# Down product of the last but one expert ahead of the last expert's gate and up, and rank products of earlier tiles ahead of the wait for the last choice

### Which function is being tuned?

```python
p_group = softmax(x2 @ w_rg + b_rg);  g_val, g_idx = top_k(p_group, 1)
e_val, e_loc = top_k(softmax(expert logits of that group), 2)
gates = g_val * e_val / sum(e_val)
# each expert, on the rows that chose it:
hdn = silu(xb @ w_gate[e]) * (xb @ w_up[e])
y   = hdn @ w_down[e]
x   = layer_norm(alpha * x + sum of gates * y)
```

### Which lines change?

TensorE and ScalarE finish expert 30 (its down product, and the emptying of that product's bank) before they begin gate and up of expert 31; so far the down product of 30 stood inside the step of 31. VectorE and the queues of the loads keep their order. In the ranks, the products with tiles chosen earlier stand ahead of the wait for the last chosen tile, and the counts of all tokens per expert, which only feed a flag for experts with more than 64 rows, move behind the first search for rows.

```diff
 # ScalarE
-            for e in range(NE):
+            for e in range(NE - 1):
                 q = e // 2 + 1
                 step(e // 6, e % 6, ((e - 1) // 6, (e - 1) % 6) if e else None, (q // 3, q % 3) if e % 2 and q < NPAIR else None)
-            output(NE // 6, NE % 6 - 1)
+            for e in range(NE - 2, NE):
+                output(e // 6, e % 6)
+                if e + 1 < NE:
+                    step((e + 1) // 6, (e + 1) % 6, None, None)
...
 # VectorE
-            dve.wait_ge(ro_rank, 3 * layer + j + 1)
+            dve.wait_ge(ro_rank, 4 * layer + j + 1)
...
+            dve.wait_ge(ro_rank, 4 * layer + 4)
             link(V_.tensor_reduce(GT[0:1, 3:4], bank[RK_BANKS[2]][0:1, NE:2 * NE], AX.X, ALU.max))
...
 # TensorE
         def ranks(layer, j):
-            pe.wait_ge(ro_hot, 3 * layer + j + 1)
             out, (_, n) = bank[RK_BANKS[j]], TILES[STEPS[j]]
+            if j > 0:
+                pe.wait_ge(ro_hot, 3 * layer + j)
             for q in range(j):
                 rows = TILES[STEPS[q]][1]
                 mm(out[0:n, 0:NE], ONE[0:rows, 0:n], HOT[0:rows, STEPS[q], :], start=q == 0, stop=False)
-            last = mm(out[0:n, 0:NE], TRI[0:n, 0:n], HOT[0:n, STEPS[j], :], start=j == 0, stop=True)
-            if j == 2:
-                for q in range(3):
-                    rows = TILES[STEPS[q]][1]
-                    last = mm(out[0:1, NE:2 * NE], ONE[0:rows, 0:1], HOT[0:rows, STEPS[q], :], start=q == 0, stop=q == 2)
+            pe.wait_ge(ro_hot, 3 * layer + j + 1)
+            mm(out[0:n, 0:NE], TRI[0:n, 0:n], HOT[0:n, STEPS[j], :], start=j == 0, stop=True).then_inc(ro_rank, 1)
+
+        def counts(layer):
+            out = bank[RK_BANKS[2]]
+            for q in range(3):
+                rows = TILES[STEPS[q]][1]
+                last = mm(out[0:1, NE:2 * NE], ONE[0:rows, 0:1], HOT[0:rows, STEPS[q], :], start=q == 0, stop=q == 2)
             last.then_inc(ro_rank, 1)
...
-            for q in range(2):
-                find_rows(q)
+            find_rows(0)
+            counts(layer)
+            find_rows(1)
             gathered(0)
             step(0, 0, None)
             output(0, 0)
-            for e in range(1, NE):
+            for e in range(1, NE - 1):
                 step(e // 6, e % 6, ((e - 1) // 6, (e - 1) % 6) if e > 1 else None)
-            output(NE // 6, NE % 6 - 1)
+            for e in range(NE - 2, NE):
+                output(e // 6, e % 6)
+                if e + 1 < NE:
+                    step((e + 1) // 6, (e + 1) % 6, None)
```

### What does the profiler show before the change?

How to read it: one execution, slowest core, us unless ns; L and a number is a source line. 1 busy time by engine, 2 the same in 40 slices (tenths; PEclk the granted TensorE clock), 3 DMA queues, 4 the chain that set the end, 5 groups by cost and what they waited for, 6 DMA issues and landing times.

```text
span 1491.9 us, 14846 instructions
## 1 busy us (share of the span) xinstructions
PE 1287.9 (86%) x5760; PEld 584.5 (39%) x5760; DVE 328.2 (22%) x1086; ACT 259.9 (17%) x569; POOL 120.1 (8%) x167
## 2 busy tenths in 40 slices
PE   7999999689988998898884998769988989889892
PEld 5756544433323332333223775433333323323230
DVE  0153225522111111111004222431111111111004
ACT  1123340121111111111113000111111111111113
POOL 3101110100000100000001000100100010000001
PEclk9999799779999999999996999769999999999996
DMA  8840534939999999999998344349999999999983
GB/s 212 220 170 21 170 99 173 415 139 421 417 421 420 420 422 420 421 420 417 422 361 303 147 169 171 137 158 373 422 421 420 421 419 421 420 420 421 420 351 100
DMA packets 94940, 474.29 MB, mean 318 GB/s; under 512 B 16147, under 2 KB 21827, under 8 KB 78484
## 3 DMA queue, kind: packets, MB, share of 16 engines
q1 hardware_dynamic: 82700, 456.65, 76.1%
q0 software_dynamic: 11104, 13.80, 3.6%
q10 hardware_dynamic: 1064, 2.86, 0.7%
HBM read 474.85 MB, written 22.52 MB: 333 GB/s over the span
## 4 chain that ended last, share of the span: by engine, by line
PE 41%; DMA 37%; SPq 7%; issue 7%; DVE 5%; POOL 2%; ACT 1%; ACTq 0%; POOLq 0%; DVEq 0%
DMA mem<-w_exp_up 34%; PE bank L1577 9%; PE bank L1574 7%; SPq L406 7%; PE bank L1696 6%; PE bank L1589 4%; PE bank L1458 4%; PE bank L1270 4%; ACT mem L648 1%; PE bank L1421 1%; PE bank L1528 1%; DVE mem L1220 1%; DMA mem<-y_rows 1%; PE bank L1340 1%; PE bank L1358 1%
## 5 line engine op out<-in xcount | busy, mean ns | idle before, releaser
L1577 PE MATMUL bank<-mem 128*64 128x512 f32 x1024 | 497.5, 643 | 86.5 <-DMA mem<-w_exp_up 86.5
L1574 PE MATMUL bank<-mem 128*64 128x512 f32 x1024 | 507.4, 645 | 4.2 <-ACT mem L648 3.0
L1577 PEld LDWEIGHTS bank<-mem 128*64 128x64 f32 x1024 | 145.4, 147 | 349.6 <-issue 221.6
L648 ACT COPY mem<-bank 64x512 f32<-64x512 f32 (+7 forms) x351 | 169.8, 503 | 568.8 <-PE bank L1589 194.5
L1589 PE MATMUL bank<-mem 128*64 128x512 f32 x1024 | 241.9, 605 | 2.1 <-DVE mem L1192 2.1
L1187 DVE TENSOR_TENSOR mem<-mem,bank 64x512 f32<-64x512 f32 x64 | 44.3, 692 | 612.8 <-ACT mem L651 612.8
L1574 PEld LDWEIGHTS bank<-mem 128*64 128x64 f32 x1024 | 141.5, 147 | 78.4 <-issue 70.6
L1270 PE MATMUL bank<-mem 128*128 128x128 f32 (+4 forms) x790 | 123.8, 290 | 54.8 <-DVE mem L1059 15.3
L1270 PEld LDWEIGHTS bank<-mem 128*128 128x128 f32 (+4 forms) x790 | 89.2, 166 | 151.7 <-issue 104.4
L651 ACT ACTIVATE mem<-bank 64x512 f32<-64x512 f32 x64 | 37.6, 588 | 590.4 <-PE bank L1577 590.4
L1589 PEld LDWEIGHTS bank<-mem 128*64 128x64 f32 x1024 | 70.7, 138 | 122.0 <-issue 115.6
(11 more groups left out here) (184 smaller groups left out, 622.3 us busy)
## 6 DMA issues: line engine op xcount, KB each, us to landing
mem<-w_exp_gate SPq DMA_DIRECT2D x64, 2048.0 KB, 33.0
mem<-w_exp_up SPq DMA_DIRECT2D x64, 2048.0 KB, 31.4
mem<-w_exp_down SPq DMA_DIRECT2D x64, 2048.0 KB, 35.2
mem<-w_conv_in SPq DMA_DIRECT2D x6, 2048.0 KB, 19.8
mem<-w_attn_in SPq DMA_DIRECT2D x5, 2048.0 KB, 16.6
mem<-w_attn_out SPq DMA_DIRECT2D x1, 4096.0 KB, 16.4
mem<-cache_k_a SPq DMA_DIRECT2D x16, 256.0 KB, 2.5
mem<-y_rows SPq DMA_DIRECT2D x8, 512.0 KB, 6.3
```

The source lines that it names most:

```text
L648: return nc.scalar.copy(out, in_)
L1574: mm(out[0:CAP, :], x[:, c, :], wg[:, c, :], start=c == 0, stop=c == DC - 1)
L1577: last = mm(out[CAP:2 * CAP, :], x[:, c, :], wu[:, c, :], start=c == 0, stop=c == DC - 1)
```

### How fast was the old version?

| what | before |
|---|---|
| time, median of 3 runs | 1493.34 us (1493.04 to 1494.23) |
| span of the profiled execution | 1491.9 us |
| TensorE matmul busy | 1287.9 us (86%) |
| VectorE busy | 328.2 us (22%) |
| ScalarE busy | 259.9 us (17%) |
| chain that ended last, by engine | PE 41%, DMA 37%, queue of SyncE 7%, issue 7%, DVE 5% |
| transfers | 474.29 MB, mean 318 GB/s |

### Did it help?

New time over old: 1.0066, so slower.

| what | before | after |
|---|---|---|
| time, median | 1493.78 us (1493.04 to 1494.35, 4 runs) | 1504.53 us (1499.91 to 1509.35, 4 runs) |
| ratio to before, 95% interval | | 1.0066 (1.0042 to 1.0090) |
| span of the profiled execution | 1491.9 us | 1507.6 us |
| TensorE waits for up weights | 86.5 us | 80.6 us |
| TensorE waits for down weights | none listed | 17.8 us |

The kernel became slower by 10.75 us. The profiled execution of after is its slowest run. About 4.6 us of its longer span arise ahead of anything that the change touches: the transposes ahead of the first rank product of layer 0 stood at 273.37 instead of 268.73 us (and the last choice of that layer at 298.18 instead of 293.54), and in the 20 us from 260 on TensorE's granted clock was 0.83 of full speed, against 1.00 before.

A forecast was written before the change was run, and what follows sets the result against it. Weights set the pace in the expert stages (TensorE waited 86.5 us for up weights). Tails losing 2 x 7.5 us, less 2.4 us from the ranks, give 12.6 us slower: 1506 us, range 1500 to 1511.

The forecast's parts named there:

- The main cause: End of each expert stage: TensorE stands at down of expert 30, in layer 1 until about 1451, awaiting its weights.
- The landing time: Layer 1: down weights of expert 30 land near 1451, with two loads of some 4.8 us each before about 1455.5.
- The price of the tail: End of each expert stage: last down product ends about 7.5 us later, in layer 1 near 1470.5 instead of 1462.98.
- the clock of the down products: Last two down products of a layer: expert 30's about 4.5 us with some of it slow, expert 31's 3.65 us.
- The rank products: Routing: VectorE's 2.14 us wait for the last product shrinks, one of six products remaining; gain 1 to 1.3 us a layer.
- on the path: Routing: the 1 to 1.3 us a layer shortens the kernel, since expert 0 waits for the rows found.
- The sum: Whole kernel: 2 x 7.5 us lost less 2.4 us won, 12.6 us slower.
- The strongest way to the other side: Down weights of 30 there by 1442.7, tails about 1.5 us shorter each, about 1488 us with ranks; chance of faster 0.06.

### Why was the prediction right, and which terms were off?

**The main cause, as forecast.** The prediction said that TensorE would stand at the down product of expert 30 until weights land that are loaded behind the up weights of 31. That is the cause of the loss: in the changed kernel TensorE waits 9.74 us (layer 0) and 8.10 us (layer 1) there, released by the load of down weights, where before it waited 3 us for up weights and ran gate and up of 31 in the rest of that time. With the wait alone taken away (expert 30 uses down weights that are long there) the kernel took 1487.97 us instead of 1504.53. With the last loads in the order of use it took 1497.73, and the wait moved to the up weights. With the new order alone, without the rank products, it took 1512.43, so the order costs 18.5 us. The Trainium skill, page "DMA: Bandwidth & Descriptors", section "Queues, rings and completion order", says that each DMA engine consumes the descriptors of a ring in order; the trace agrees, as the wait changed from down to up weights when the two loads changed places.

**The landing time, right in number.** The prediction read the up weights of 31 at 1446.2 and the end of all transfers at 1455.5, and put the load in between near 1451, 8.3 us behind the moment (1442.7) from which the product could run, or 8.8 us of idle time behind the transposes. Measured were 9.74 and 8.10 us of waiting in the changed kernel, and 9.75 and 9.72 with the order alone. The number was better than its reason, that two loads of 2 MB lie in that rest. In the kernel before only 1.6 MB moved from 1446.2 to 1456 (the last column is GB/s, the one ahead of it the mean busy share of the DMA engines), so most of both loads had moved before the up weights were complete:

```profile
1446.20:1451.00 4.80, 4.79 (x16) 1.50 (x18) 0.00 (x0) 0.00 (x0) 0.00 (x0) 0.64 0.53 214
1451.00:1456.00 5.00, 5.00 (x26) 1.69 (x24) 0.35 (x1) 0.59 (x1) 0.00 (x0) 1.00 0.29 120
```

Why the loads still became complete some 5 us apart (in layer 0, behind the start of the transposes of expert 30, the down weights of 30 at 10.20 us in the changed kernel and those of 31 at 15.33 us in the kernel without the wait) no run shows.

**The price of the tail, right in kind and too small.** Forecast were 7.5 us a layer; with the order alone the time from the transposes of expert 30 to the end of the last down product grew from 21.2 us to 31.0 (760.46 to 791.44) and 31.4 (1449.31 to 1480.67), about 10 us a layer. The wait was 1 us longer than forecast, and the term that was most mis-sized is the clock of the down products: 4.5 and 3.65 us were put down for them, and they took 6.19 and 5.27 us in layer 0, 6.52 and 5.35 in layer 1. In the changed kernel the granted clock was 0.58 in the down product behind the 9.74 us wait, and 1.00 in gate and up, which took 7.0 us instead of the 8 to 8.8 forecast. So the slow part moved from gate and up to the down products, and with the order alone there was more of it.

**The rank products, right in sign and far too small.** The prediction gave 1 to 1.3 us a layer for five of six small products moved out of the way of VectorE's wait. The wait itself fell from 2.14 to 0.43 us, 1.7 a layer, but the rank products alone made the kernel 8.8 us faster (1485.08 us; by the interval 4.3 to 10.0). The step that failed is "on the path" taken as one for one: TensorE also returns to full clock sooner. In layer 1 the first down product took 3.65 instead of 5.20 us at a granted clock of 1.00 instead of 0.69. By the first gate product of expert 1 (28.2 us behind the last choice in layer 0 and 28.7 in layer 1, instead of 32.7 and 32.8) 4.5 and 4.2 us had been won, which is about all of the 8.8: 1.75 and 2.0 us of it up to the first gate product of expert 0, and 2.7 and 2.2 behind it, by the same products at a higher clock. Five useless products a layer in TensorE's idle stretches of the old kernel won 4.7 us without any change of the ranks, so the clock has that much to give there. This split is read from one execution of each kernel, and whether the two rank products or the three counts among the five moved ones did more was not tried.

**The sum, right by errors that cancel.** Forecast: 15 lost, 2.4 won, 12.6 us slower. Measured separately: 18.5 lost, 8.8 won, which leaves 9.7; together 10.75. The strongest way to the other side (down weights of 30 there ahead of the up weights of 31, about 1488 us) did not happen, but the kernel in which the wait was taken away came to 1487.97 us. That the forecast for this side agrees is luck, since its parts were wrong: the moved down product won nothing, the ranks all of it.

### What carries over to other kernels?

A product moved ahead of another must find its operands loaded ahead of the other's: read the order of the load queue before the order of the engine, because here a load 2 MB later in the queue cost 18.5 us, and to swap the two loads only moved the wait to the other product (1497.73 us). Price a change in two parts, since the good half of this one (1485.08 us alone) was hidden by the bad half. And when TensorE comes out of a long wait, a start 1.7 us earlier can be worth more than 1.7 us, or a longer wait more than its length, because the products behind it change their clock.

### What did the runs show of the hardware?

The same 16 products of a down product took 3.65 us at a granted clock of 1.00, 5.2 to 5.35 at 0.68 or 0.69, and 6.10 at 0.58. A value between belongs to a stretch with both levels in it: in gate and up of expert 0 in layer 1 of the kernel before, the granted clock was 0.50 (1.2 GHz) from 989.6 to 993.0 and 1.00 (2.4 GHz) from 994.2 to 998.0, and pairs of a gate and an up product started 0.85 us apart in the first stretch and 0.43 in the second. The low level did not come only behind long waits. In the kernel without the wait for down weights gate and up of expert 31 ran at 1.00, TensorE then idled 1.51 us ahead of the transposes and 0.52 us ahead of the last down product of layer 1, and that ran 5.35 us at 0.68; in the changed kernel the same two idle times, 1.50 and 0.52 us, stood ahead of one of 3.65 us at 1.00. The Trainium skill, page "TensorE: Matmul & The Clock Gate", section "What's actually happening", lists two states, an idle one at 1.2 GHz and a busy one at 2.4 GHz. The rows agree with these levels. The idle time directly ahead of a product does not tell by itself at which of them it runs, as these two rows show.
